# The end of a diffusion-step kernel: final scaling moved between engines, one more tile summed on VectorE, last store in halves

### What is the reference?

```python
def rms_norm(x, g):
    xf = x.astype(jnp.float32)
    y = xf * lax.rsqrt(jnp.mean(xf * xf, axis=-1, keepdims=True) + EPS)
    return (y * g.astype(jnp.float32)).astype(x.dtype)
...
    xp = xp + g2 * grouped_moe(h2, w_router, b_router, moe_w_gate[l], moe_w_up[l], moe_w_down[l])
...
    xs = xs + g2 * grouped_moe(h2, w_router, b_router, moe_w_gate[l], moe_w_up[l], moe_w_down[l])
y_prompt = rms_norm(xp, final_g)
y_sample = rms_norm(xs, final_g)
```

### What does the change do?

`FIRST` goes from 3 to 4: VectorE adds the gathered rows of tile 3 too, and TensorE only picks the last expert's rows for it. For tiles 0 to 2 (`SPLIT = 3`) the finishing product leaves VectorE: ScalarE multiplies the tile by the inverse root (a `Copy` with a scale for each row), and GpSimd multiplies the result by the gain. VectorE takes the inverse of tiles 0 to 2 before it adds the PSUM result of the next tile. Tiles 3 and 4 are still finished on VectorE; tile 4 is finished and stored in two halves of 512 columns. Semaphores are added for the new steps.

```diff
-FIRST = 3
+FIRST = 4
+SPLIT = 3
...
-        for c in range(TT):
-            sp.wait_ge(S["out_ready"], c + 1)
-            if c < 4:
-                sp.dma_start(t["y_sample"][0, c * P:(c + 1) * P], fy[:, c, 1, :]).then_inc(S["out_done"], 16)
+        for c in range(TT - 1):
+            if c < SPLIT:
+                sp.wait_ge(S["out_ready"], c + 1)
             else:
-                sp.dma_start(t["y_prompt"][0], fy[:, c, 1, :]).then_inc(S["out_done"], 16)
-        sp.wait_ge(S["out_done"], 16 * TT)
+                sp.wait_ge(S["late_ready"], c - SPLIT + 1)
+            sp.dma_start(t["y_sample"][0, c * P:(c + 1) * P], fy[:, c, 1, :]).then_inc(S["out_done"], 16)
+        for hf in range(2):
+            cols = slice(512 * hf, 512 * hf + 512)
+            sp.wait_ge(S["late_ready"], TT - 1 - SPLIT + hf + 1)
+            sp.dma_start(t["y_prompt"][0, :, cols], fy[:, TT - 1, 1, cols]).then_inc(S["out_done"], 16)
+        sp.wait_ge(S["out_done"], 16 * (TT + 1))
...
             sc.activation(ss[:, 1, d:d + 1], ss[:, 0, d:d + 1], ACT.Sqrt).then_inc(S["sqrt3_ready"], 1)
+            if d < SPLIT:
+                act.wait_ge(S["rms3_ready"], d + 1)
+                sc.activation(fy[:, d, 1, :], x[:, d, :], ACT.Copy, scale=ss[:, 2, d:d + 1]).then_inc(S["scaled3_ready"], 1)
...
-        def finished(c):
+        def finished(c, parts):
             dve.wait_ge(S["rms3_ready"], c + 1)
-            v.scalar_tensor_tensor(fy[:, c, 1, :], x[:, c, :], ss[:, 2, c:c + 1], bc[:, 2, :],
-                                   ALU.mult, ALU.mult).then_inc(S["out_ready"], 1)
+            w = D // parts
+            for hf in range(parts):
+                cols = slice(w * hf, w * hf + w)
+                v.scalar_tensor_tensor(fy[:, c, 1, cols], x[:, c, cols], ss[:, 2, c:c + 1], bc[:, 2, cols],
+                                       ALU.mult, ALU.mult).then_inc(S["late_ready"], 1)
...
             if c >= 1:
                 mean_square(c - 1)
+            if 1 <= c <= SPLIT:
+                inverse(c - 1)
             for hf in range(2):
                 dve.wait_ge(S["sum_ready"], 2 * c + hf + 1)
...
-            if c >= 1:
+            if c > SPLIT:
                 inverse(c - 1)
-                finished(c - 1)
+                finished(c - 1, 1)
         mean_square(TT - 1)
         inverse(TT - 1)
-        finished(TT - 1)
+        finished(TT - 1, 2)
...
+        for c in range(SPLIT):
+            pool.wait_ge(S["scaled3_ready"], c + 1)
+            g.tensor_tensor(fy[:, c, 1, :], fy[:, c, 1, :], bc[:, 2, :], ALU.mult).then_inc(S["out_ready"], 1)
         pool.wait_ge(S["vcache_out"], 16)
```

More of the change, by code:

```diff
@@ L335, in build @@
         xt_full xt_evac_a xt_evac_d gu_full silu_done hid_done hidT_full hidT_evac_a hidT_evac_d y_full y_left y_right bcend_in
-        sel_ready sel_full sel_evac_a sel_evac_d tab_ready scale_ready sum_ready x2_ready ssq3_ready ms3_ready sqrt3_ready rms3_ready out_ready out_done
+        sel_ready sel_full sel_evac_a sel_evac_d tab_ready scale_ready sum_ready x2_ready ssq3_ready ms3_ready sqrt3_ready rms3_ready out_ready scaled3_ready late_ready out_done
         more_in more_xt more_xt_evac more_y more_y_evac more_out
```

### What did one profiled run look like?

The page is one execution under the profiler, slowest core; times in us unless marked ns, Lnnn a source line. Parts: engine busy times, 40 slices in busy tenths (PEclk is TensorE's granted clock), DMA queues, the critical chain, the costliest instruction groups (busy, mean ns, idle before and its releaser), DMA issues.

```text
span 693.7 us, 13771 instructions
## 1 busy us (share of the span) xinstructions
PE 651.5 (94%) x5890; PEld 438.4 (63%) x5890; DVE 260.8 (38%) x546; ACT 136.8 (20%) x313; POOL 156.7 (23%) x184
## 2 busy tenths in 40 slices
PE   3899999999999999999989999999999889989985
PEld 2646555647456776544579795967687648766832
DVE  5310099920034785242368612022112111212176
ACT  6112200111146674211131010000010000001112
POOL 5117950720015551031104201000000000000050
PEclk9999999999999999999999999999999989999998
DMA  9995860606968303094196998979999999999783
GB/s 323 390 332 81 255 243 1 243 0 240 328 221 326 122 2 123 1 329 186 44 377 234 351 367 308 389 273 364 387 388 347 395 384 385 385 395 392 328 306 151
DMA packets 50736, 185.47 MB, mean 267 GB/s; under 512 B 7504, under 2 KB 9961, under 8 KB 46320
## 3 DMA queue, kind: packets, MB, share of 16 engines
q1 hardware_dynamic: 43408, 163.18, 63.5%
q0 software_dynamic: 7152, 21.32, 9.7%
q10 hardware_dynamic: 112, 0.04, 0.0%
HBM read 162.28 MB, written 22.31 MB: 266 GB/s over the span
## 4 chain that ended last, share of the span: by engine, by line
PE 86%; DMA 7%; issue 2%; DVE 2%; ACT 1%; POOL 1%; SPq 0%; POOLq 0%; ACTq 0%; DVEq 0%
PE bank L1952 17%; PE bank L1651 12%; PE bank L1775 10%; PE bank L1979 6%; PE bank L1960 5%; PE bank L1970 5%; PE bank L1714 5%; DMA slots<-in_w_ada 4%; PE bank L1656 4%; PE bank L1594 4%; PE bank L1612 3%; PE bank L1809 2%; PE bank L1933 2%; DMA scratch_yd<-re 2%; PE bank L1987 2%
## 5 line engine op out<-in xcount | busy, mean ns | idle before, releaser
L1952 PE MATMUL bank<-rc,rb 128*64 128x108 f32 (+6 forms) x1536 | 89.5, 256 | 6.6 <-issue 5.0
L1952 PEld LDWEIGHTS bank<-rc,rb 128*64 128x64 f32 (+1 forms) x1536 | 87.9, 146 | 6.8 <-issue 4.5
L1651 PE MATMUL bank<-ra,slots 128*128 128x512 f32 x192 | 83.3, 594 | 0.4 <-DVE ra L941 0.4
L1775 PE MATMUL bank<-slots,rc 128*128 128x512 f32 x160 | 69.9, 593 | 0.0
L1651 PEld LDWEIGHTS bank<-ra,slots 128*128 128x128 f32 x192 | 36.2, 190 | 45.6 <-issue 44.6
L956 DVE SCALAR_TENSOR_TENSOR re<-re,cwT 128x670 f32<-128x670 f32 x60 | 52.3, 949 | 0.0
L1775 PEld LDWEIGHTS bank<-slots,rc 128*128 128x128 f32 x160 | 29.9, 190 | 34.9 <-issue 34.9
L610 ACT ACTIVATE rb<-bank 128x512 f32<-128x512 f32 (+1 forms) x64 | 30.3, 524 | 109.5 <-PE bank L1651 49.6
L1526 POOL COPY gi<-ridx 128x1 uint32<-128x1 uint32 x14 | 3.5, 250 | 206.4 <-PE bank L1933 193.9
L1409 POOL TENSOR_TENSOR mod<-mod,vecT 128x8 f32<-128x8 f32 (+1 forms) x8 | 19.6, 2451 | 126.7 <-ACT mod L610 126.6
L1952 PE MATMUL bank<-rc,slots 128*64 128x96 f32 (+3 forms) x896 | 43.1, 241 | 3.4 <-issue 3.4
(11 more groups left out here) (317 smaller groups left out, 868.6 us busy)
## 6 DMA issues: line engine op xcount, KB each, us to landing
slots<-in_w_ada SPq DMA_DIRECT2D x10, 2048.0 KB, 12.9
slots<-in_moe_w_gate SPq DMA_DIRECT2D x8, 2048.0 KB, 13.1
rb<-in_moe_w_gate SPq DMA_DIRECT2D x8, 2048.0 KB, 16.3
slots<-in_moe_w_up SPq DMA_DIRECT2D x8, 2048.0 KB, 16.7
slots<-in_moe_w_down SPq DMA_DIRECT2D x8, 2048.0 KB, 16.8
rb<-in_moe_w_up SPq DMA_DIRECT2D x8, 2048.0 KB, 15.7
rb<-in_moe_w_down SPq DMA_DIRECT2D x8, 2048.0 KB, 13.4
scratch_yd<-rb SPq DMA_DIRECT2D x1, 7680.0 KB, 21.2
```

The lines of the kernel that those rows point to most:

```text
L1651: ins = mm(b[:, :], w[:, k, m * P:(m + 1) * P], hT[:, k, 0:NLAT], start=k == 0, stop=k == KD - 1)
L1775: ins = mm(b[:, :], mT[:, k, i * P:(i + 1) * P], wo[k // 4][:, k % 4, 512 * hf:512 * hf + 512], start=k == 4, stop=k == 3)
L1952: ins = mm(bank[q + h][a * m:a * m + m, f * n:f * n + n], w[:, k, o:o + m], rows[:, k, 0:n], start=k == 0, stop=k == KD - 1)
```

### What were the times without the change?

| | |
|---|---|
| median of 3 runs | 695.09 us (693.07 to 695.63) |
| profiled execution, its own time | 695.47 us |
| its span, first to last instruction | 693.7 us |
| granted TensorE clock, mean | 0.989 |
| busy TensorE / VectorE / ScalarE / GpSimd | 94% / 38% / 20% / 23% |
| start of the first gather of the final stage | 659.05 us |
| last store handed to its queue | 690.64 us |

### What happened to the run time?

Change in run time: +0.61%.

The changed kernel takes 699.27 us (median of 8, 697.52 to 701.06), the kernel before 695.18 us (693.07 to 695.64): ratio 1.0061, 95% interval 1.0040 to 1.0081. It is slower by about 4.1 us. The profiled execution of the changed kernel took 699.93 us, its span 698.0 us.

What follows compares the result with a forecast made beforehand. VectorE was taken to bound the last 35 us: 7.44 + 5.08 + 1.83 + 1.31 = 15.7 us, last addition near 685.7 instead of 687.4. With 0.2 us from halves, about 1.8 us go: 693.3 us, range 691.8 to 695.4.

Steps and rivals of the forecast that it cites:

- A gain of 1.8 us: Last 35 us: last addition near 685.7 instead of 687.4, plus 0.2 us from storing halves; about 1.8 us, 0.26%.
- that GpSimd's three products run beside VectorE's work and cost nothing: Last stage: GpSimd's three products of 2.34 us each lie beside VectorE's additions, adding nothing to the sum.
- The strongest way to the other side: Last stage: GpSimd's products block VectorE's additions for their full 7.0 us, time near 700.3 us; slower by over 0.5% 0.03.
- the bad case: Last stage: products block VectorE's additions for the full 7.0 us, ending near 700.3 us; given little weight.
- GpSimd's stores landing ahead of the last one: End of the kernel: the stores of GpSimd's three products end earlier than the last store; no size given.
- The stretch from tile 1's row additions to the last PSUM addition: VectorE from 670.06: three pairs 7.44, four PSUM additions 5.08, three waits 1.83, one Square 1.31; 15.7 us.
- Inverses ahead of the next addition: VectorE, last stage: waits for ScalarE's root before the next PSUM addition, 0.61 us each, three waits 1.83 us.
- ScalarE kept pace: ScalarE, last stage: its scaling, an estimated 1.06 us like its Square, does not hold up VectorE.
- TensorE's part for tile 4 was off the path: Last stage: without tile 3's matmuls TensorE is about 2.6 us earlier, and VectorE becomes the limit.
- halves of the last store: Behind the last addition: the chain is unchanged, and storing halves saves an estimated 0.2 us.

### Why was the prediction wrong?

**The main cause.** A gain of 1.8 us was forecast; the kernel lost 4.1 us. The loss is GpSimd's three products. With them left out, and all else of the change kept, the kernel took 694.42 us beside 694.35 before (ratio 0.9999, 0.9980 to 1.0018). They cost twice: two of them stopped VectorE on the path to the end, and the last ended so late that GpSimd's closing DRAIN record became the end of the program.

**The step that failed: that GpSimd's three products run beside VectorE's work and cost nothing.** The strongest way to the other side was named, products that block VectorE's additions, and a slowdown was given 3%, on the reading that VectorE's instructions with an operand in PSUM and those with three operands show no stretch beside GpSimd. The first form did not answer the question: the row additions read both operands from SBUF. For the second form the reading was wrong, and the trace of the kernel before shows the opposite. In its convolution VectorE runs 60 three-operand instructions that read two tensors in SBUF, `yc` and `acc` (L956; durations in ns are min/median/max):

```profile
L956 DVE SCALAR_TENSOR_TENSOR re<-re,cwT x60: 902/906/3002, 91.2 to 142.6; 128x670 f32<-128x670 f32 x60
```

```profile
L1409 POOL TENSOR_TENSOR mod<-mod,vecT x8: 193/212/18163, 22.4 to 361.6; 128x8 f32<-128x8 f32 x4, 128x16 f32<-128x16 f32 x4
```

```profile
90.92 2.59 POOL L1461 TENSOR_TENSOR re<-re,rc 128x1024 f32<-128x1024 f32 x1
91.23 52.28 DVE L956 SCALAR_TENSOR_TENSOR re<-re,cwT 128x670 f32<-128x670 f32 x60
...
125.42 18.16 POOL L1409 TENSOR_TENSOR mod<-mod,vecT 128x16 f32<-128x16 f32 x1 [28.96 <-ACT mod L610]
```

The first of the 60 was issued while GpSimd's L1461 ran, and took 3.00 us instead of 0.91. GpSimd's small L1409, issued into the middle of the chain, took 18.16 us instead of 0.21 and ended with the chain, at 143.6. In the changed kernel each pair of row additions that met a product took 4.50 us instead of 2.48, twice, 4.04 us on VectorE's path; products of half the width stretched a pair by 0.94 us instead of 2.02; an addition with an operand in PSUM beside a product took its usual time. The Trainium skill states this on the page "SBUF — State Buffer", section "Who interferes with whom": a VectorE instruction with two SBUF inputs contends with a GpSimd instruction that reads SBUF, and the contention is for an exclusive lock. The trace agrees on both sides: the product took 3.25 us instead of 2.35 because an addition was running, the next addition 3.26 us instead of 1.24 because the product was. The size given for the bad case was too large: 7.0 us for three products, where only two met such additions, at 2.02 us each. That its 700.3 us lies near the measured 699.27 is luck: it held neither the loss at the end nor the gain that was missing.

**The missing step: the end of GpSimd's program.** The forecast had GpSimd's stores landing ahead of the last one, and took that for the end of GpSimd's part. Its DRAIN record ended 7.4 us after its last product, at 697.8 us, 1.6 us after SyncE was through. With the third product alone left out, the rows of VectorE stayed as they were and the span ended 5.85 us after its last addition instead of 7.45, which the times alone (696.84 us, ratio 1.0047) could not have parted from the changed kernel; with one product of 0.20 us added late to the kernel before, that kernel took 698.24 us (ratio 1.0063, 1.0038 to 1.0087).

**The step that was mis-sized: what there was to gain.** The stretch from tile 1's row additions to the last PSUM addition was forecast to fall from 17.4 to 15.7 us. Without the products it was 15.2 us, so the sum for the new order was near. But 17.4 came from one execution of three: TensorE, after 2.2 us of waiting for gathered rows, summed tile 3 at a granted clock of 0.5 (its 1.2 GHz level), 3.46 us for what took 1.98 in the two later profiles of the same kernel. In those the stretch was 14.3 and 15.4 us. VectorE's PSUM additions waited for TensorE for 2.3 us in the trace of the forecast, for 0 and 1.0 us in the later two, so there was less to gain than the forecast took. And VectorE's own path had grown: 15.2 us in the new order without the products, where it took 14.3 us in the execution in which it never waited for TensorE. The three products taken off it (3.84 us) were outweighed by the row additions, the waits for the root and the Square that came in. By the times the new arrangement gained nothing that shows even without its faults (0.9999).

**What held.** Inverses ahead of the next addition cost VectorE a wait of 0.6 us each; ScalarE kept pace, its scaling at 1.15 us where 1.06 was estimated; TensorE's part for tile 4 was off the path; halves of the last store, for which 0.2 us was put in without a row, saved about 0.4 us from the last PSUM addition to the landing of the last store (5.9 us before, 5.5 after), which the drain then hid.

**What stays open.** In the traces the two causes make 5.7 us between the changed kernel and the one without products; the times make it about 4.3 us (0.62%), with an uncertainty near 1.3 us on each of the two ratios. TensorE's clock fell at tile 3's sum in one of the three profiles of the kernel before; how often it does in other executions stays open.

### What carries over to other kernels?

Before work goes to an idle GpSimd, look at where the operands of VectorE's instructions at that moment lie: two in SBUF and they take turns with the product, one in PSUM and they run side by side. A copy from SBUF to SBUF was stretched too, from 0.43 us to 1.07 beside a GpSimd product in the kernel before. A duration far above the median of its line, as 3.00 beside 0.91 us, is the sign to look for in the trace. Let GpSimd's last instruction end well ahead of the last store; here 7.4 us of drain followed it. And take the base of a small forecast from more than one profile, above all where the stage begins with a wait of TensorE.

### What did the runs show of the hardware that was not expected?

- GpSimd's closing drain ended 7.4 us after its last product, whether that was 2.35 us long (128x1024) or 0.20 us (128x8), and 8.5, 8.9 and 10.6 us after its last gather instruction in the three profiles of the kernel before. The wait it causes is put down to TensorE's queue in the list of waits; the drain records show that TensorE had been done for 14 us.
- TensorE's granted clock fell to 0.5 after 2.23 us of idleness in one profile of the kernel before, and stayed at full speed after 2.02 us in another, with the same work ahead of it. In the changed kernel it was 0.50 from 673 to 675 us, behind a wait of 1.88 us, so the length of the wait does not tell the cases apart.
